# Key stage of a hybrid attention layer: feature-major tiles loaded from memory and multiplied by a spread root, in place of token-major tiles transposed by DMA

**Trace summary.** One profiled execution on the slowest core, in us unless ns is written; L12 is line 12 of the kernel. 1 busy time (PEld: TensorE's weight loads), 2 busy tenths in 40 slices (PEclk: granted clock), 3 DMA queues, 4 the chain that ended last, 5 costly groups with the idle time before them and its releaser, 6 DMA issues. The chain is left out here.

```text
span 2723.4 us, 46366 instructions; the slowest of 8 cores (2708.9 to 2723.4 us)
## 1 busy us (share of the span) xinstructions
PE 2393.8 (88%) x13416; PEld 1096.4 (40%) x13416; DVE 1196.5 (44%) x2651; ACT 1742.5 (64%) x2572; POOL 530.3 (19%) x441
## 2 busy tenths in 40 slices
PE   2588888887956899999999999999988779999999
PEld 1254444444422334344443444444333335444444
DVE  4444555554754413131331322333334446776676
ACT  0465666665435799999999999899888614111111
POOL 0112444342022000324232132130000011121110
PEclk8698888888978899999999999999999889999999
DMA  8999999993622101121201111110004053122203
GB/s 229 207 203 198 212 210 210 196 213 94 169 73 53 30 1 28 49 49 47 52 26 45 36 34 40 38 52 3 20 20 119 8 155 88 47 71 54 58 5 124
DMA packets 284421, 242.91 MB, mean 89 GB/s; under 512 B 208546, under 2 KB 241842, under 8 KB 283860
## 3 DMA queue, kind: packets, MB, share of 16 engines
q1 hardware_dynamic: 264660, 195.63, 30.0%
q0 software_dynamic: 19520, 44.31, 7.1%
HBM read 189.34 MB, written 25.45 MB: 79 GB/s over the span
## 5 line engine op out<-in xcount | busy, mean ns | idle before, releaser
L1915 ACT ACTIVATE PT<-bk 128x1024 bf16<-128x1024 f32 x1168 | 1138.7, 1024 | 157.9 <-PE bk L1769 97.7
L1769 PE MATMUL bk<-MQ,KTx 128*128 128x512 bf16 x2176 | 656.2, 382 | 24.8 <-DVE MQ L2066 15.6
L1788 PE MATMUL bk<-PT,Vreg 128*128 128x512 bf16 x2176 | 643.6, 379 | 11.0 <-DVE osb L2001 9.6
L588 PE MATMUL bk<-Wkv,xT 128*128 128x512 bf16 (+1 forms) x1024 | 239.4, 386 | 98.1 <-DMA xT<-xn 81.4
L1788 PEld LDWEIGHTS bk<-PT,Vreg 128*128 128x128 bf16 x2176 | 208.3, 97 | 283.1 <-issue 43.5
L2291 ACT ACTIVATE rst<-bk 128x512 f32<-128x512 f32 x128 | 76.5, 597 | 349.7 <-PE bk L2240 319.8
L1769 PEld LDWEIGHTS bk<-MQ,KTx 128*128 128x128 bf16 x2176 | 165.4, 98 | 254.4 <-issue 202.5
L2017 DVE TENSOR_SCALAR rsc<-bk 128x1 f32<-128x1 f32 x128 | 20.0, 156 | 498.7 <-PE bk L1811 487.6
L2255 PE MATMUL bk<-W2b,hid 128*128 128x512 bf16 x1024 | 222.3, 379 | 0.0
L698 ACT ACTIVATE xjunk<-Woutb 128x1024 bf16<-128x1024 f32 x128 | 135.5, 1059 | 104.6 <-DMA Woutb<-xr 90.2
L2369 DVE TENSOR_TENSOR KTx<-bk,KTx 128x512 f32<-128x512 f32 x256 | 175.8, 691 | 40.4 <-DVE KTx L2369 31.3
(11 more groups left out here) (242 smaller groups left out, 2860.7 us busy)
## 6 DMA issues: line engine op xcount, KB each, us to landing
Woutb<-xr SPq DMA_DIRECT2D x128, 512.0 KB, 5.4
wld<-w_ada POOLq DMA_DIRECT2D x64, 256.0 KB, 3.1
Vreg<-w_ff SPq DMA_DIRECT2D x32, 512.0 KB, 3.3
KTx<-xr SPq DMA_DIRECT2D x16, 512.0 KB, 5.6
out<-KTx SPq DMA_DIRECT2D x16, 512.0 KB, 2.7
KTx<-w_ada SPq DMA_DIRECT2D x2, 2048.0 KB, 22.0
xt_scr<-xT SPq DMA_DIRECT2D x16, 256.0 KB, 5.7
KTx<-w_in POOLq DMA_DIRECT2D x16, 256.0 KB, 6.8
```

The lines of the kernel that those rows point to most:

```text
L588: e.matmul(o, lhsT=xT[q % 2][:, k, c0:c0 + 128], rhs=m.Wkv[:, k, 256:256 + n], start=(k == 0), stop=False)
L1769: mm = e.matmul(o, lhsT=lk, rhs=MQ[p][g][:, s_ // 16, :], start=True, stop=(mk is None))
L1788: mm = e.matmul(OB[g], lhsT=lv, rhs=PT[n % NPT][:, g * 512:(g + 1) * 512], start=(idx == 0), stop=(idx == nb - 1))
L1915: e.activation(out=PT[n % NPT][:], in_=SC[n % 2][:], func=AF.Exp).then_inc(a_e, 1)
```

**Timings so far.**

| what | value |
|---|---|
| time, median of 3 runs | 2739.76 us (2730.7 to 2845.03) |
| profiled execution, span of the slowest core | 2723.4 us |
| spans of all cores in it | 2708.9 to 2723.4 us |
| TensorE busy, whole span | 88% |
| VectorE, ScalarE, GpSimd busy, whole span | 44%, 64%, 19% |
| DMA share of its 16 engines, tenths, first 10 of 40 slices | 8999999993 |
| TensorE granted clock, tenths, first 10 of 40 slices | 8698888888 |
| queue of the hardware DMA, whole span | 195.63 MB |

**Computes.**

```python
h = rms_norm(x, norm1_g) * (1.0 + sc1) + sh1          # x * rsqrt(mean(x*x) + eps)
proj = h @ w_in
kc, vc, ksl, vsl, kw, vw = ...                        # six groups of 128 columns of proj
k_cmp = rms_norm(compress_blocks(kc, *cmp_k))         # block MLP over 32 tokens
v_cmp = compress_blocks(vc, *cmp_v)
k_sel, k_win = rms_norm(ksl), rms_norm(kw)            # per head of 64
```

**Patch.** The host hands the kernel x a second time, as `xf`, with features on the partitions. Each step loads both forms in f32. The token-major one feeds only the sum of squares. Its reciprocal root is spread by TensorE over all partitions of a PSUM bank (`pe_r`: a transposition of a column broadcast to 128 columns), and VectorE multiplies the feature-major tile by it and writes `xT` in bf16 (`dve_xt`). The root of the tile and the roots of the keys are now taken by one instruction. The small products of the block MLP move to banks 2 and 3. There are three slots of each form, in place of four of one.

```diff
+    m.xf = din("xf", [NT, 128, 1024])
...
+                m.xe = sb("xe", [128, 2 * D], F32, st)
+                slots = [m.early[:, j * D:(j + 1) * D] for j in range(4)] + [m.xe[:, j * D:(j + 1) * D] for j in range(2)]
+                m.xs, m.xfs = slots[0:3], slots[3:6]
...
-    def sp_turn(e, s):
-        q, c0 = s // 4, (s % 4) * 128
-        e.wait_ge(v_xn, s + 1)
-        turn_free(e, q)
-        e.dma_start_transpose(out=xT[q % 2][:, :, c0:c0 + 128], in_=xn[s % 3][:]).then_inc(d_t[s % 3], 16)
...
-        for s in range(NT + 6):
-            if 0 <= s - NX < NT and not by_pe(s - NX):
-                sp_turn(e, s - NX)
-            if NX <= s < NT:
-                e.wait_ge(v_xn, s - NX + 1)
+        for s in range(NX, NT + 7):
+            if s < NT:
+                e.wait_ge(a_xs, s - NX + 1)
                 e.dma_start(out=xs[s % NX], in_=m.xr[s * 128:(s + 1) * 128, :]).then_inc(d_x[s % NX], 16)
+            if NX <= s - 3 < NT:
+                e.wait_ge(v_xt, s - 3 - NX + 1)
+                e.dma_start(out=m.xfs[s % NX], in_=m.xf[s - 3, :, :]).then_inc(d_xf[s % NX], 16)
...
     def pe_p(e, s):
-        turned(e, s)
+        e.wait_ge(v_xt, s + 1)
...
+    def pe_r(e, s):
+        e.wait_ge(v_rr, s + 1)
+        if s >= 1:
+            e.wait_ge(v_xt, s)
+        e.transpose(out=rbank, in_=kst[(s + 1) % 2][:, 2, 0:1].broadcast_to([128, 128]), identity=ident[:]).then_inc(p_r, 1)
...
     def pe(e):
-        for s in range(STEPS):
-            if s < NT:
+        for s in range(-3, STEPS):
+            if 0 <= s < NT:
                 pe_p(e, s)
+            if s + 3 < NT:
+                pe_r(e, s + 3)
             if 0 <= s - 3 < NT:
                 pe_kt(e, s - 3)
...
-        e.activation(out=xjunk[:], in_=xs[s % NX], func=AF.Square, accum_out=xst[:, s % 4, 0:1]).then_inc(a_xs, 1)
-        e.wait_ge(a_xs, s + 1)
-        e.activation(out=xst[:, s % 4, 1:2], in_=xst[:, s % 4, 0:1], func=AF.Sqrt, scale=1.0 / D, bias=m.epsc[:, 0:1]).then_inc(a_xr, 1)
+        e.activation(out=xs[s % NX], in_=xs[s % NX], func=AF.Square, scale=0.25, accum_out=kst[(s + 1) % 2][:, 0, 0:1]).then_inc(a_xs, 1)
...
+    def act_rt(e, s):
+        e.activation(out=t[:, 1, c], in_=t[:, 0, c], func=AF.Sqrt, scale=1.0 / 64, bias=m.epsc[:, 0:1]).then_inc(a_rt, 1)
...
-    def dve_x(e, s):
-        e.wait_ge(a_xr, s + 1)
-        e.reciprocal(out=xst[:, s % 4, 2:3], in_=xst[:, s % 4, 1:2]).then_inc(v_xr, 1)
-        e.tensor_scalar(out=xn[s % 3][:], in0=xs[s % NX], scalar1=xst[:, s % 4, 2:3], scalar2=None, op0=ALU.mult).then_inc(v_xn, 1)
+    def dve_rr(e, s):
+        e.reciprocal(out=t[:, 2, c], in_=t[:, 1, c]).then_inc(v_rr, 1)
+
+    def dve_xt(e, s):
+        q, c0 = s // 4, (s % 4) * 128
+        e.wait_ge(p_r, s + 1)
+        e.wait_ge(d_xf[s % NX], 16 * (s // NX + 1))
+        if s % 4 == 0:
+            turn_free(e, q)
+        e.tensor_tensor(out=xT[q % 2][:, :, c0:c0 + 128], in0=xfs[s % NX], in1=rbank.unsqueeze(1).broadcast_to([128, 8, 128]),
+                        op=ALU.mult).then_inc(v_xt, 1)
...
     def dve(e):
+        for s in range(-XA, STEPS):
+            if 0 <= s + 2 < NT:
+                dve_xt(e, s + 2)
+            if has_x(s) or has_k(s):
+                dve_rr(e, s)
             if 0 <= s - 1 < NT:
                 dve_k(e, s - 1)
```

More of the change, by code:

```diff
@@ L240, in build @@
                 m.posT = sb("posT", [64, 2, 32], BF16, st)
-                m.d_x = [sem("kv_d_x%d" % j) for j in range(4)]
+                m.d_x, m.d_xf = [sem("kv_d_x%d" % j) for j in range(3)], [sem("kv_d_xf%d" % j) for j in range(3)]
+                m.xe = sb("xe", [128, 2 * D], F32, st)
+                slots = [m.early[:, j * D:(j + 1) * D] for j in range(4)] + [m.xe[:, j * D:(j + 1) * D] for j in range(2)]
+                m.xs, m.xfs = slots[0:3], slots[3:6]
                 m.d_w1 = sem("kv_d_w1")
@@ L341, in sp @@
         e.wait_ge(d_wst[3], 16)
-        for s in range(4):
-            e.dma_start(out=m.early[:, s * D:(s + 1) * D], in_=m.xr[s * 128:(s + 1) * 128, :]).then_inc(m.d_x[s], 16)
+        for s in range(3):
+            e.dma_start(out=m.xs[s], in_=m.xr[s * 128:(s + 1) * 128, :]).then_inc(m.d_x[s], 16)
+            e.dma_start(out=m.xfs[s], in_=m.xf[s, :, :]).then_inc(m.d_xf[s], 16)
     def pool(e):
@@ L350, in pool @@
         e.memset(m.brow2, 0.0).then_inc(g_set, 1)
-        e.wait_ge(m.d_x[3], 16)
+        e.wait_ge(m.d_xf[2], 16)
         for kv in range(2):
@@ L448, in stage_kv @@
     cols, banks, ident, identb = m.cols, m.banks, m.ident, m.identb
-    NX, NG = 4, NT // 4
-    xs = [m.early[:, j * D:(j + 1) * D] for j in range(NX)]
-    xn = [sb("xn%d" % j, [128, D], BF16, st) for j in range(3)]
+    NX, NG = 3, NT // 4
+    xs, xfs = m.xs, [x.rearrange("p (k t) -> p k t", k=8) for x in m.xfs]
     xT = [sb("xT%d" % j, [128, 8, 512], BF16, st) for j in range(2)]
-    xst = sb("xst", [128, 4, 3], F32, st)
-    kst = [sb("kst%d" % j, [128, 3, 4], F32, st) for j in range(2)]
+    kst = [sb("kst%d" % j, [128, 3, 5], F32, st) for j in range(2)]
     sq = sb("sq", [128, 2, 128], F32, st)
@@ L462, in stage_kv @@
     spill = sb("spill", [128, 2, 16], BF16, st)
-    xjunk = sb("xjunk", [128, 1024], BF16, st)
     hidT = sb("hidT", [128, 8, 128], BF16, st)
@@ L467, in stage_kv @@
     cst = sb("cst", [128, 3, 2], F32, st)
-    d_x, d_sv = m.d_x, [sem("kv_d_sv0"), sem("kv_d_sv1")]
+    d_x, d_xf, d_sv = m.d_x, m.d_xf, [sem("kv_d_sv0"), sem("kv_d_sv1")]
     d_kw, d_vw = [sem("kv_d_kw0"), sem("kv_d_kw1")], [sem("kv_d_vw0"), sem("kv_d_vw1")]
     d_w1, d_ov = m.d_w1, sem("kv_d_ov")
[L472 to L478, removed]
+    a_xs, a_rt, v_rr, p_r, v_xt = sem("kv_a_xs"), sem("kv_a_rt"), sem("kv_v_rr"), sem("kv_p_r"), sem("kv_v_xt")
+    rbank = banks[7][:, 0:128]
+    XA = 4
+    p_p, a_ks, a_v = sem("kv_p_p"), sem("kv_a_ks"), sem("kv_a_v")
+    v_kss, v_kn, p_kt, v_kt = sem("kv_v_kss"), sem("kv_v_kn"), sem("kv_p_kt"), sem("kv_v_kt")
     p_c, a_c, v_cc, a_sp, v_sp = sem("kv_p_c"), sem("kv_a_c"), sem("kv_v_cc"), sem("kv_a_sp"), sem("kv_v_sp")
@@ L505, in cmp_at, with nq_at @@
         return None
-    def kt_banks(q):
-        return banks[0], banks[1] if q % 2 else banks[7]
     def p_bank(s):
         return banks[4 + s % 3]
+    def nq_at(j):
+        return min(sum(1 for q in range(NG) if 4 * q + 4 < [t for t in range(STEPS) if cmp_at(t) == (j, 4)][0]), NG)
     def cmp_done(stage, step):
@@ L519, in stage_kv, with has_x, has_k, stat_cols @@
     STEPS = NT + 6
[L522 to L535, removed]
+    def has_x(s):
+        return 0 <= s + XA < NT
+    def has_k(s):
+        return 0 <= s - 1 < NT
+    def stat_cols(s):
+        return slice(0 if has_x(s) else 1, 1 + ((4 if window(s - 1) else 2) if has_k(s) else 0))
+    def n_rt(s):
+        return s + XA + 1
     def turn_free(e, q):
@@ L572, in sp @@
                     e.dma_start(out=m.VOn[:, :, g, 66:132], in_=m.ovw_d[:, :, :]).then_inc(d_ov, 16)
-            if s >= 6 and s % 8 in (5, 6):
-                sp_save(e, s - 6)
+            if s >= 7 and s % 8 in (6, 7):
+                sp_save(e, s - 7)
         e.wait_ge(d_ov, 80)
@@ L594, in pe_kt @@
         if s % 4 == 0 and q >= 1:
-            e.wait_ge(v_kt, 2 * (q - 1) + 1)
+            e.wait_ge(v_kt, 2 * q)
             e.wait_ge(a_kt, q)
[L597 to L604, removed]
+        mm = e.transpose(out=banks[0][:, c0:c0 + 128], in_=kn[s % 3][:, 0, :], identity=ident[:])
         if window(s):
-            mm = e.transpose(out=bw[:, c0:c0 + 128], in_=kn[s % 3][:, 1, :], identity=ident[:])
+            mm = e.transpose(out=banks[1][:, c0:c0 + 128], in_=kn[s % 3][:, 1, :], identity=ident[:])
         mm.then_inc(p_kt, 1)
[L609 to L618, removed]
     def pe_c(e, q):
@@ L624, in pe_c @@
         for h in range(2):
+            if h == 0 and cmp_done(4, 4 * q + 4):
+                e.wait_ge(a_kc, cmp_done(4, 4 * q + 4))
+            if h == 1 and cmp_done(2, 4 * q + 4):
+                e.wait_ge(v_c, CSTEPS * (cmp_done(2, 4 * q + 4) - 1) + 2)
             for k in range(8):
@@ L660, in pe_cmp @@
             e.wait_ge(a_hid, 8 * j + 8)
[L661 to L664, removed]
+            e.wait_ge(v_cc, min(4 * j + 5, NG))
             for kv in range(2):
                 for g in range(2):
-                    o = 128 + (kv * 2 + g) * 64
+                    o = (kv * 2 + g) * 64
                     for ch in range(2):
-                        mm = e.matmul(banks[7][:, o:o + 64], lhsT=hidT[:, (kv * 2 + g) * 2 + ch, :], rhs=W2c[:, kv, ch, :],
+                        mm = e.matmul(banks[3][:, o:o + 64], lhsT=hidT[:, (kv * 2 + g) * 2 + ch, :], rhs=W2c[:, kv, ch, :],
                                       start=(ch == 0), stop=(ch == 1))
@@ L673, in pe_cmp @@
             e.wait_ge(v_c, CSTEPS * (j + 1))
-            e.transpose(out=banks[7][:, 384:512], in_=ckn[:].rearrange("p g d -> p (g d)"), identity=ident[:]).then_inc(p_ckt, 1)
+            e.wait_ge(a_c, nq_at(j))
```

(89 more changed lines are left out.)

**Estimate beforehand.** The prediction took TensorE's work and DMA engines filled by transposes to bound the key stage. From 4.39 us, a step falls to 4.2 to 4.25, saving 19 to 25 us plus a few at its start: 2717 us, within 2670 to 2770.

**After the run.** Slower: a run takes 3.2% more time than it did.

The changed kernel takes 2821.12 us (median of 4 runs, 2813.44 to 2825.47) against 2736.55 us for the one before on the same chip: a ratio of 1.032, 95% interval 1.0296 to 1.0344. It is slower by 3.2%, some 88 us. In the profiled execution the slowest core's span is 2812.4 us, 89.0 us more than the 2723.4 of before.

A forecast was written before the change was run, and what follows sets the result against it.

The forecast's parts named there:

- the two floors near 4.05 us: Key stage: TensorE's own work, 3.72 + 0.35 = 4.07 us a step, and the DMA engines, 4.0 us a tile.
- The wait of 43.3 us for transposes: Key stage, projection: its 43.3 us wait over 118 steps goes with the transposes, about 47 us over 128 steps.
- One turning a step, 44 us: TensorE, key stage: one added f32 turning of 128x128 a step, priced at 347 ns, 44 us over 128 steps.
- VectorE stays under three quarters busy: Key stage: VectorE's product, even at twice the old one's 877 ns, leaves it under three quarters busy.
- 1,170 KB a tile at 293 GB/s is 4.0 us: Key stage loads: 914 KB less 256 plus 512 a tile, at 293 GB/s for a full DMA share.
- The step runs at 4.2 to 4.25 us: Key stage: a step somewhat above both floors, a gain of 0.15 to 0.2 us, 19 to 25 us in all.
- The strongest way to the other side: Key stage: eight cores drawing f32 twice get at most 240 GB/s, 4.9 us a tile, kernel about 2805 us.
- The chance of 0.13 for slower by over 2%: Whole kernel: slower by over 2% given 0.13, against 0.69 for within 2% and 0.18 for faster.

**Why the prediction was wrong.**

**The outcome and its cause.** The kernel became 3.2% slower (2821.12 against 2736.55 us), where 2717 us was forecast. The step of the sum that failed is the one from the two floors near 4.05 us to a time of 4.2 to 4.25 us a step: it left TensorE about 0.15 us of waiting a step. Measured were 5.15 us a step, of which TensorE waited 1.10 (140.8 us over 128 steps). The main cause is the second load of each tile: with the feature-major tiles not loaded the kernel took 2755.15 us, 2.2% less, and most of these 60 us are waits for tiles to land. The second is the spread of the root (the turning that puts a tile's reciprocal root on all partitions of one PSUM bank, for VectorE's product to read): 59 us, of which 44.5 are the turnings' own work, which was forecast. In shares of the time of before (1% is 27 us):

| kernel | ratio to before | what the difference is |
|---|---|---|
| as changed | 1.032 | |
| feature-major load ahead of the token-major one in the queue | 1.0238 | 0.8% below the kernel as changed: the load was issued behind an unrelated wait (the two intervals just touch) |
| feature-major tiles loaded but not read, queue in the order of the change | 1.0156 | 1.6% below the kernel as changed: waiting for them to land, late issue included |
| feature-major tiles not loaded | 1.0102 | 0.5% below the line above: the traffic |
| not loaded, and the spread left out | 0.9888 | 2.1% below the line above: the spread, its work and its waits |

So the loads cost 2.2% (60 us), the spread 2.1% (59 us), and what is left of the change is a gain of 1.1% (31 us); that 60 + 59 - 31 gives the measured 88 us follows from how the parts were taken, one after the other, and in another order they come out otherwise. The last two parts are less certain than the first, since the kernel without the spread ran on another chip: by the lengths of the key stage in the profiles the three are 61, 49 and 19 us. Moving the spread behind the turning of the keys saved 0.9% in the kernel without feature-major loads (1.0102 to 1.0016) and nothing in the full one (1.0238 with the loads reordered, 1.0224 with both).

Part of the cost of the loads is in TensorE's own time. The same instructions of the key stage (3956 and 3955 recorded) were busy 518.4 us in the changed kernel, at a granted clock of 0.85, and 497.4 us with the feature-major tiles not loaded, at 0.89. So of the 61 us between these two stages 40 are idle time, and 21 are longer work, which goes with the lower granted clock; that the waits lowered the clock is likely and was not tested.

**The wait of 43.3 us for transposes goes.** Right as an event: the projection's idle time fell from 57.9 us in a stretch of 520 us to 0.3 us in one of 480. Wrong as a gain: it came back at the spread, 96.2 us in 480, a few instructions behind the projection in TensorE's program. The forecast's sum implies 63 to 69 us for the removal, the turnings' 44 us set apart; with neither the feature-major loads nor the spread the kernel was only 31 us faster than before. There too waits had come back, 34.1 us in 480 at the turning of the keys and 22.2 us at the projection to the compressed columns, where the kernel before waited 13.1 and nothing. By the kernel's own waits they follow from the banks that the change took from these two, which the prediction put at nothing. So the 31 us are the removal less this, and what the removal is worth by itself was not measured.

**One turning a step, 44 us, is all that is added on TensorE.** Its size was right, 128 turnings were busy 44.5 us. Left out was what the turning waits for. There is one spread bank; the spread of a tile may start only when VectorE's product of the tile before has read it, and VectorE comes to that product only after the small operations of the last step. And the root comes from ScalarE, which is late once per block MLP: 21.9 us in 480, in five pieces. The step tells of TensorE's own work and not of the coupling: 49 to 59 us in place of 44, and in the full kernel the channel through which late loads stop TensorE.

**VectorE stays under three quarters busy, even with a product of twice 877 ns.** This held: the product took 1215 ns, and VectorE is about half busy (90.90 of 180 us). With loads and spread gone and the product kept, the kernel was faster than before, so the length costs little where nobody waits for it at a spread. Where the spread waits for it, the length is part of the chain, and what a shorter product would save there was not tested. The Trainium skill, VectorE: DVE Perf Modes, "The perf-mode tier table", gives a two-tensor operation on f32 one element a cycle and a one-tensor operation on f32 in SBUF two. The trace agrees in direction: 1215 ns for the product, one of whose operands is in PSUM, against 877 in the mean for the multiplication by a column, 1024 elements each.

**1,170 KB a tile at 293 GB/s is 4.0 us.** The bytes were right and the rate was not: 41.82 MB over 36 tiles is 1,162 KB, as forecast, but it came at 232 GB/s, 5.0 us a tile. The 293 was scaled up from 240 GB/s at a share of 0.82, in the first 60 us, where weights came in by loads of 2 to 3 MB. Scaled in the same way, 232 GB/s at a share of 0.81 is 286, close to it; what failed is that the DMA engines would be kept full. In the key stage a load starts only when a slot is free and the queue gets to it, and lands 6.4 to 7.1 us later in the median, more than a whole step; in one case read from the timeline its slot was empty for 5.8 us before the load was issued, and the product started 7.6 us after that, 1.42 us late. So the rate was at least in part a result of the pace: with the order changed or the tiles unread it was 246 GB/s over the same stretch. It was never more than that over any of these stretches of 120 us or longer. The Trainium skill, HBM Reference, "Specifications (TRN2)", gives each of two cores that stream together about 358 GB/s; no stretch here of such a length came near it.

**The step runs at 4.2 to 4.25 us.** This was taken a little above two floors near 4.05 us, with no term for what an engine waits for. The step was 5.15 us, with TensorE busy 79% of the time and the DMA engines' share at 0.81: neither floor was what bound it.

**The strongest way to the other side: 4.9 us a tile, 2805 us, if only 240 GB/s come.** It gave nearly the measured time, 2821.12 us, but in part by luck: the same bytes unread left the kernel at 2770.78 us, and without any of them it was still at 2755.15 us. The chance of 0.13 for slower by over 2% was too low, as the spread's chain was priced by no rival.

Left open: whether some 245 GB/s is a ceiling for such loads with eight cores drawing, or still the pace of the slots. A second spread bank was not tried, since all eight banks are in use. Nor were three parts of the change taken back by themselves: three slots of each form in place of four of one, the root of the tile taken by one instruction with the roots of the keys, and the moved banks.

**What to carry to other kernels.**

When a transfer is replaced by loads and a small operation on an in-order engine, list for each new instruction what it waits for and who stands behind it; floors from busy time say nothing of a chain that passes through a single buffer. A load must be issued when its own slot is free: in one queue, put the load whose slot frees first and whose use comes first ahead of one that waits for something else, which here was worth about 0.8%, with intervals that just touch. And ask what the removal can gain before paying for it: here 1.1%, by a kernel with neither the transposes nor the loads and the spread that replaced them.

**What the runs showed of the hardware.**

A DMA share near full is not a full use of bandwidth. Before, with transposes, the engines were taken 0.94 of the time at 208 GB/s and 61707 packets in 180 us; after, 0.81 at 232 GB/s and 21732 packets. The transposes went with a share near full, and yet a kernel with neither them nor the second loads and the spread, but with the moved banks, was only 1.1% faster.

The landing time of a 512 KB load is not fixed by its size. Median landings of the token-major tiles in 300 to 480 us: 4.4 us with no feature-major loads beside them, 5.5 us in the changed kernel, 6.4 us with the feature-major load issued first, and 8.6 us with the spread moved as well. With the feature-major tiles loaded but unread it was 6.3 us at 246 GB/s, so the 8.6 us, at 238 GB/s, are not a matter of the mean rate alone; their cause was not tested.
